# First expert stage: blocks of 256 tokens instead of 128 for what lies beyond an expert's fixed slots

### Which function is being tuned?

```python
def swiglu(h, w1, w3, w2):
    return (jax.nn.silu(h @ w1) * (h @ w3)) @ w2

def moe_swiglu(h, router_w, router_b, w1, w3, w2):
    logits = (h @ router_w).astype(jnp.float32) + router_b.astype(jnp.float32)
    top_logit, top_idx = lax.top_k(logits, TOP_K)
    top_p = jax.nn.softmax(top_logit, axis=-1)
    gates = jnp.einsum('btk,btke->bte', top_p,
                       jax.nn.one_hot(top_idx, N_EXPERTS, dtype=jnp.float32)).astype(h.dtype)
    y = jnp.zeros_like(h)
    for e in range(N_EXPERTS):
        y = y + gates[..., e:e + 1] * swiglu(h, w1[e], w3[e], w2[e])
    return y
...
            channel_mixer = lambda t, e=e: moe_swiglu(t, moe_router_w[e], moe_router_b[e],
                                                     moe_w1[e], moe_w3[e], moe_w2[e])
...
        x = layer_norm(DN_ALPHA * x + gt2 * channel_mixer(x * (1.0 + sc2) + sh2), ln_g[i, 1], ln_b[i, 1])
```

### Which lines change?

A block beyond the fixed slots has 256 columns instead of 128, and there are at most six instead of eight. Its tokens are gathered as two times 128 rows, turned into columns through four banks of the result memory without a wait between them, and copied out in four parts; the result takes four banks instead of three, and is turned back through four banks, again without a wait in between. The region of DRAM for these blocks grows from 1,024 to 1,536 rows, and so does the filling of it with zeros in an earlier stage. The eight fixed blocks are computed as before.

```diff
-        k.hier_out_d, k.moe_out_d = scratch("hier_out", [47 * 64, D]), scratch("moe_out", [8 * 152 + 8 * 128, D])
+        k.hier_out_d, k.moe_out_d = scratch("hier_out", [47 * 64, D]), scratch("moe_out", [8 * 152 + 6 * 256, D])
...
-                    for rows, n in ((k.hier_out_d[32 * 64:47 * 64, :], 15), (k.moe_out_d[8 * 152:8 * 152 + 8 * 128, :], 16)):
+                    for rows, n in ((k.hier_out_d[32 * 64:47 * 64, :], 15), (k.moe_out_d[8 * 152:8 * 152 + 6 * 256, :], 24)):
...
-    BO, TO = 128, 64
+    BO, TO, OB = 256, 128, 6
...
-        r = Routing(k, keep, "moe", E, B, BO, 8, 8, 0, False, (64, 35), (T, 64), k.moe_out_d)
+        r = Routing(k, keep, "moe", E, B, BO, OB, 8, 0, False, (64, 43), (T, TO), k.moe_out_d)
...
-            xg = sb("xg", [T, 2, D], stack=blocks)
+            xg = sb("xg", [TO, 2, D], stack=blocks)
...
-            th, hT = sb("th", [P, 2, B], stack=blocks), sb("hT", [P, FC, B], stack=blocks)
-            outT, yb = sb("outT", [P, 3, 3 * B], stack=blocks), sb("yb", [T, 2, D], stack=blocks)
+            th, hT = sb("th", [P, 2, BO], stack=blocks), sb("hT", [P, FC, BO], stack=blocks)
+            outT, yb = sb("outT", [P, 4, 512], stack=blocks), sb("yb", [TO, 2, D], stack=blocks)
+            xt_over = xt[:, :, :, :].rearrange("p a c n -> p (a c n)")[:, 0:KC * BO].rearrange("p (c n) -> p c n", c=KC)
...
-            def out_columns(o, width):
-                return k.ps[:, 4 + o // 3, o % 3 * B:o % 3 * B + width]
+            def out_columns(o):
+                return k.ps[:, 4 + o // 3, o % 3 * B:o % 3 * B + B]
+
+            def over_columns(o):
+                return k.ps[:, 4 + o // 2, o % 2 * BO:o % 2 * BO + BO]
...
-                        pool.wait_ge(x_ps, i * 6 + 3 * (E + odd + 1))
+                        pool.wait_ge(x_ps, i * 8 + (3 * E + 4 * odd + 4))
...
+                    def turn_x_over(n):
+                        for c in (2 * n, 2 * n + 1):
+                            for a in range(2):
+                                at = c % 2 * BO + a * TO
+                                mm = pe.transpose(k.ps[:, n, at:at + TO], xg[:, a, c * P:(c + 1) * P], k.square("ident"))
+                        return mm
+
+                    def turn_y_over(n):
+                        a, j = n // 2, n % 2
+                        for q in range(4):
+                            o = 4 * j + q
+                            at = o % 2 * BO + a * TO
+                            mm = pe.transpose(k.ps[:, n, q * P:(q + 1) * P], outT[:, o // 2, at:at + TO], k.square("ident"))
+                        return mm
+
...
+                    def down_over(f, slot):
+                        for o in range(KC):
+                            at = f % 4 * D + o * P
+                            mm = pe.matmul(over_columns(o), wb[:, slot, at:at + P], hT[:, f, :],
+                                           start=f == 0 and o % 2 == 0, stop=f == FC - 1 and o % 2 == 1)
                         return mm
...
-                        for n in range(3):
-                            turn_x(*ROUNDS[n], T=TO).then_inc(x_ps, 1)
-                            pe.wait_ge(xt_ready, i * 6 + (3 * b + n + 1))
-                            pe.sem_inc(k.passed.sem, 1)
+                        for n in range(4):
+                            turn_x_over(n).then_inc(x_ps, 1)
+                        pe.wait_ge(xt_ready, i * 8 + (3 * E + 4 * odd + 4))
+                        pe.sem_inc(k.passed.sem, 1)
...
-                                half_hidden(f, q, 2 * q + f % 2, xt[:, 0, :, 0:BO], n % RING_M, BO).then_inc(signal, 1)
+                                half_hidden(f, 2 * q + f % 2, xt_over, n % RING_M, BO).then_inc(signal, 1)
...
-                            mm = down(f, n % RING_M, BO)
+                            mm = down_over(f, n % RING_M)
...
-                            turn_y(n, TO).then_inc(y_ps, 1)
-                            pe.wait_ge(y_taken, i * 8 + (4 * b + n + 1))
-                            pe.sem_inc(k.passed.sem, 1)
+                            turn_y_over(n).then_inc(y_ps, 1)
+                        pe.wait_ge(y_taken, i * 8 + (4 * b + 4))
+                        pe.sem_inc(k.passed.sem, 1)
...
+                    def take_out_over():
+                        act.activation(outT[:, 0:2, :], k.ps[:, 4:6, :], ACT.Copy)
+                        return act.activation(outT[:, 2:4, :], k.ps[:, 6:8, :], ACT.Copy)
...
+                    def take_y_over(n):
+                        a, j = n // 2, n % 2
+                        return act.activation(yb[:, a, j * 512:(j + 1) * 512], k.ps[:, n, :], ACT.Copy)
...
-                        take_out().then_inc(out_taken, 1)
+                        take_out_over().then_inc(out_taken, 1)
...
-                            take_y(n, TO).then_inc(y_taken, 1)
+                            take_y_over(n).then_inc(y_taken, 1)
...
-                                          yb[0:TO, a, :]).then_inc(over_stored, 16)
+                                          yb[:, a, :]).then_inc(over_stored, 16)
...
+                    def take_x_over(n):
+                        return dve.tensor_copy(xt_over[:, 2 * n:2 * n + 2, :],
+                                               k.ps[:, n, :].rearrange("p (c n) -> p c n", n=BO))
...
-                        for n in range(3):
-                            dve.wait_ge(x_ps, i * 6 + (3 * b + n + 1))
-                            take_x(n, 0, BO).then_inc(xt_ready, 1)
+                        for n in range(4):
+                            dve.wait_ge(x_ps, i * 8 + (3 * E + 4 * odd + n + 1))
+                            take_x_over(n).then_inc(xt_ready, 1)
```

More of the change, by code:

```diff
@@ L2577, in gather_block @@
                     pool.indirect_dma_start(
-                        out=xg[:, a, :], out_offset=None, in_=rows_d,
+                        out=xg[0:T, a, :], out_offset=None, in_=rows_d,
                         in_offset=bass.IndirectOffsetOnAxis(ap=r.slot_token[:, 2 * b + a:2 * b + a + 1],
@@ L2639, in _, with turn_x @@
                 def _(pe):
-                    def turn_x(lo, hi, T=T):
+                    def turn_x(lo, hi):
                         for c in range(lo, hi):
@@ L2646, in turn_x, with turn_y @@
                         return mm
-                    def turn_y(n, T=T):
+                    def turn_x_over(n):
[11 more added lines that the diff above has]
+                        return mm
+                    def turn_y(n):
                         a, j = n // 2, n % 2
@@ L2655, in turn_y, with half_hidden @@
                         return mm
-                    def half_hidden(f, q, bank, xs, slot, width=B):
+                    def half_hidden(f, bank, xs, slot, width=B):
                         n = SLABS[f // 4] * P
@@ L2663, in half_hidden, with down @@
                         return mm
-                    def down(f, slot, width=B):
+                    def down(f, slot):
                         for o in range(KC):
                             at = f % 4 * D + o * P
-                            mm = pe.matmul(out_columns(o, width), wb[:, slot, at:at + P], hT[:, f, 0:width],
+                            mm = pe.matmul(out_columns(o), wb[:, slot, at:at + P], hT[:, f, 0:B],
                                            start=f == 0 and o % 3 == 0, stop=f == FC - 1 and (o % 3 == 2 or o == KC - 1))
+                        return mm
+                    def down_over(f, slot):
[3 more added lines that the diff above has]
+                                           start=f == 0 and o % 2 == 0, stop=f == FC - 1 and o % 2 == 1)
                         return mm
@@ L2703, in _ @@
                                 slot = piece(b, piece_of(f, q))
-                                half_hidden(f, q, 2 * q + u % 2, xt[:, b % 2, :, :], slot).then_inc(signal, 1)
+                                half_hidden(f, 2 * q + u % 2, xt[:, b % 2, :, :], slot).then_inc(signal, 1)
                             if b and 1 <= f < 5:
@@ L2763, in take_out, with take_y @@
                     def take_out():
-                        act.activation(outT[:, 0:2, :], k.ps[:, 4:6, 0:3 * B], ACT.Copy)
+                        act.activation(outT[:, 0:2, 0:3 * B], k.ps[:, 4:6, 0:3 * B], ACT.Copy)
                         return act.activation(outT[:, 2, 0:2 * B], k.ps[:, 6, 0:2 * B], ACT.Copy)
-                    def take_y(n, T=T):
+                    def take_out_over():
+                        act.activation(outT[:, 0:2, :], k.ps[:, 4:6, :], ACT.Copy)
+                        return act.activation(outT[:, 2:4, :], k.ps[:, 6:8, :], ACT.Copy)
+                    def take_y(n):
                         a, j = n // 2, n % 2
                         return act.activation(yb[0:T, a, j * 512:(j + 1) * 512], k.ps[0:T, 7, :], ACT.Copy)
+                    def take_y_over(n):
+                        a, j = n // 2, n % 2
+                        return act.activation(yb[:, a, j * 512:(j + 1) * 512], k.ps[:, n, :], ACT.Copy)
                     def store_rounds(b, n):
```

(11 more changed lines are left out.)

### Where does the old version spend its time?

The page is one execution under the profiler, slowest core; times in us unless marked ns, Lnnn a source line. Parts: engine busy times, 40 slices in busy tenths (PEclk is TensorE's granted clock), DMA queues, the critical chain, the costliest instruction groups (busy, mean ns, idle before and its releaser), DMA issues. The chain is left out here.

```text
span 3616.5 us, 61255 instructions
## 1 busy us (share of the span) xinstructions
PE 3026.8 (84%) x27367; PEld 2066.2 (57%) x27367; DVE 1090.3 (30%) x1777; ACT 554.4 (15%) x1010; POOL 181.1 (5%) x139
## 2 busy tenths in 40 slices
PE   3999478888887999997699999986698866976884
PEld 0454268888723444444599999986243634543542
DVE  0401378877552010236311111011301743110112
ACT  0000234333121000001200100000201531000001
POOL 0000011111110000000100000000000000000000
PEclk9999599999978999997799999988799887999997
DMA  8421321111131624530577777762221005999994
GB/s 348 141 74 58 99 70 52 52 52 52 44 118 53 153 70 133 208 135 33 193 261 275 237 267 276 268 213 94 94 70 64 1 1 221 394 427 426 426 427 189
DMA packets 246712, 612.21 MB, mean 169 GB/s; under 512 B 27188, under 2 KB 136278, under 8 KB 230968
## 3 DMA queue, kind: packets, MB, share of 16 engines
q1 hardware_dynamic: 217704, 522.93, 39.3%
q10 hardware_dynamic: 15968, 54.41, 3.9%
q0 software_dynamic: 12784, 30.99, 3.1%
HBM read 565.64 MB, written 42.63 MB: 168 GB/s over the span
## 5 line engine op out<-in xcount | busy, mean ns | idle before, releaser
L2661 PE MATMUL ps<-moe_xt,moe_wb 128*128 128x152 f32 (+1 forms) x3520 | 456.4, 292 | 2.3 <-DVE moe_xt L2823 2.3
L2661 PEld LDWEIGHTS ps<-moe_xt,moe_wb 128*128 128x128 f32 x3520 | 451.7, 193 | 2.8 <-issue 2.0
L1620 PE MATMUL ps<-ffn_h,ffn_wb 128*128 128x512 f32 x704 | 304.4, 595 | 15.5 <-PEq L1515 15.5
L2339 PE MATMUL ps<-hier_wb,hier_xt 128*64 128x256 f32 x2048 | 244.1, 395 | 72.3 <-DMA hier_wb<-in_expert_w_up 35.1
L2339 PEld LDWEIGHTS ps<-hier_wb,hier_xt 128*64 128x64 f32 x2048 | 162.3, 142 | 165.2 <-issue 68.8
L1620 PEld LDWEIGHTS ps<-ffn_h,ffn_wb 128*128 128x128 f32 x704 | 134.5, 191 | 185.4 <-issue 185.4
L2668 PE MATMUL ps<-moe_hT,moe_wb 128*128 128x152 f32 (+1 forms) x1760 | 227.2, 290 | 0.0
L2668 PEld LDWEIGHTS ps<-moe_hT,moe_wb 128*128 128x128 f32 x1760 | 222.7, 190 | 0.0
L834 PE MATMUL ps<-AT,X 64*64 64x64 f32 x4608 | 162.4, 227 | 45.5 <-DVE X L1126 29.2
L834 PEld LDWEIGHTS ps<-AT,X 64*64 64x64 f32 x4608 | 152.4, 141 | 58.6 <-DVE X L1126 33.2
L1689 PE MATMUL ps<-ffn_g,ffn_wd 128*128 128x512 f32 x352 | 153.0, 598 | 2.6 <-PEq L1583 2.6
(11 more groups left out here) (477 smaller groups left out, 3859.5 us busy)
## 6 DMA issues: line engine op xcount, KB each, us to landing
moe_wb<-in_moe_w SPq DMA_DIRECT2D x60, 2048.0 KB, 10.3
hier_wb<-in_expert_w_gate SPq DMA_DIRECT2D x32, 2048.0 KB, 36.6
hier_wb<-in_expert_w_up SPq DMA_DIRECT2D x32, 2048.0 KB, 36.9
hier_wb<-in_expert_w_down SPq DMA_DIRECT2D x32, 2048.0 KB, 38.4
moe_wb<-in_moe_w SPq DMA_DIRECT2D x30, 1536.0 KB, 8.0
wb_ada<-in_ada_w SPq DMA_DIRECT2D x8, 3072.0 KB, 18.7
ada_late<-in_ada_w ACTq DMA_DIRECT2D x8, 3072.0 KB, 9.6
ffn_wb<-in_ffn_w SPq DMA_DIRECT2D x22, 1024.0 KB, 7.8
```

The lines of the kernel that those rows point to most:

```text
L1620: mm = pe.matmul(k.ps[:, bank + q, :], wb[:, j, q, c, o * P:(o + 1) * P], h[:, c, :], start=c == 0, stop=c == KC - 1)
L2339: mm = pe.matmul(k.ps[both_halves(a), bank, 0:256], xs[:, c, :], wb[:, slot, at:at + 256], start=c == 0, stop=c == KC - 1)
L2661: mm = pe.matmul(k.ps[:, bank, 0:width], wb[:, slot, at:at + P], xs[:, c, :], start=c == 0, stop=c == KC - 1)
```

### What were the times without the change?

| what | value |
|---|---|
| time, median of 3 runs | 3620.21 us (3614.24 to 3620.54) |
| the profiled execution's own time | 3618.36 us |
| its span in the profile | 3616.5 us |
| PE busy | 3026.8 us (84% of the span) |
| weight loads on PE | 2066.2 us (57%) |
| DVE, ACT, POOL busy | 1090.3, 554.4, 181.1 us |
| mean granted clock of PE, share of full speed | 0.916 |
| read from and written to HBM | 565.64 and 42.63 MB |

### What was expected?

TensorE was taken to set the pace where the change acts. One block of about 125 us replacing two of 149 us together gives 24 us less, 3596 us; the range, covering two experts' blocks too, was 3588 to 3727 us.

### What happened to the run time?

Run time went down by 0.56%.

The changed kernel takes 3596.86 us (median of 6 runs, 3590.53 to 3601.48); the kernel before, timed beside it, takes 3615.12 us over its 6 runs. The ratio is 0.9944 with a 95% interval of 0.993 to 0.9958: about 20 us less by the ratio, 18.3 us by the medians. The profiled execution's span is 3595.5 us, against 3616.5 us.

The account below looks back on a forecast made before the run.

Parts of the forecast that it names:

- Whose blocks they are: Blocks beyond the fixed slots: one expert with more than 280 tokens owns both, so one block replaces two, 24 us less.
- the other case: Two experts with 153 to 280 tokens each keep two blocks: 101 us added, about 3721 us; chance of slower 0.44.
- The products: Gate, up and further products of a block of 256: same 528 records, twice the columns, 114 us instead of 61.9.
- The turning: Turning and copying around a block's products: four banks without waits save perhaps 2 us, leaving about 125 us a block.
- The end of the loop: Behind the last block: no term of its own; nothing else in the diff was held worth more than a few us.
- The time: Whole kernel: 149 - 125 = 24 us less, about 3596 us; chance of faster by over 0.2% 0.53.

### Why the total came out as forecast and two of its terms did not

The main cause of the shorter time is in the blocks beyond the fixed slots: from the first turning of tokens into columns to the last store they take 124.04 us instead of 148.60. One expert holds 281 to 408 tokens, so two blocks of 128 became one of 256, and that block turns its tokens and results through four banks without waiting in between. The two parts are of similar size. With the larger block alone, waits kept between the turns, this stretch takes 133.18 us (15.4 less), and the kernel 0.9967 of the time before. With the turning through four banks alone, at 128 tokens, it takes 136.06 us (12.5 less), and the kernel 0.9969. Together they give 24.6 us and not the sum of 27.9, as the turning saves 12.5 us in two blocks and only 9.1 in one. Behind the blocks the change gives 5.7 us back, so that the stage gains about 19 us; the kernel measured 0.9944 of the time before (0.993 to 0.9958).

- **Whose blocks they are.** The forecast could not tell this from the profile and held one crowded expert for slightly likelier than two. One it is: the kernel after has 352 gate and up records of 256 columns, which is one block. That this case came was in part luck, and the reason given for it, a shift that raises one expert's score for all tokens, was not tested. The price for the other case, two blocks of 256 at about 3721 us, was 10 us high: with a second, empty block forced to run the kernel took 3710.8 us, in one run.
- **The products.** For the 528 matmul records of a block of 256, half the cost of records of 512 columns was forecast, 114 us, and 114.24 us were measured. Two blocks of 128 had taken 61.67 and 61.93 us: 9.4 us of the gain are here.
- **The turning.** This step failed, though its sum came out. "Four banks without waits save perhaps 2 us of turning" was too small: they save 9.1 us a block at 256 tokens (133.18 against 124.04, of which 1.5 lie in the products, 115.76 against 114.24), and 5.9 to 6.7 us at 128 (68.70 and 67.36 us a block against 74.55 and 74.05, of which 0.55 and 1.07 lie in the products). The other error hid it: the 12.6 us around the products of a block of 128 were carried over to a block with twice the tokens, and with the waits kept these are 133.18 - 115.76 = 17.4 us there. So 12.6 - 2 = 10.6 us were forecast and 4.76 + 5.04 = 9.8 measured. That the two errors nearly cancel is luck.
- **The end of the loop.** The forecast put nothing for the stretch between the last store and the summing up of the stage's rows, and it grew from 13.10 to 18.84 us. TensorE's sequencer holds it: of the loop's branches behind the last block three are long (4.90, 6.13 and 4.75 us) where two were before (4.63 and 4.71). The one more goes with the second block of the pair, which no longer runs and is jumped over. With a second block forced to run there are again two, and the stretch is 12.60 us; with the loop cut from three pairs to one it is 6.32 us, and the kernel takes 3582.28 us, 0.9913 of the time before. The larger store, which lands in 4.3 us, does not explain it: with the second block forced it is as large.
- **The time.** 24 us less than 3620.21 us were forecast; about 19 us less were seen in the stage, and the kernel before itself measured 3615.12 us beside the changed one. That 3596 us met 3596.86 us so closely is luck in this: a gain too large was taken from a start too high.

The Trainium skill, in "Runtime: NRT & Kernel Launch", section "Instruction fetch mechanics", says that a taken branch to code outside the part that an engine holds waits for a DMA fetch of that code. The trace fits this in part. During the 6.13 us branch behind the last block of the kernel after, nothing but two packets of code moves, as the DMA view of that stretch shows (the busy share in tenths over 40 slices of it; packets, MB; then for the queue the share of 16 engines).

```profile
DMA  0007000000000000000000004000000000000000
...
DMA packets 2, 0.03 MB, mean 5 GB/s; under 512 B 0, under 2 KB 0, under 8 KB 0
...
q8 instruction: 2, 0.03, 2.9%
```

But the second packet has moved by about 3.8 us of the 6.13, and what fills the rest is not shown; nor does the view say for which engine a packet is. Why the third round of the same loop jumps in 0.2 us is not shown either. That the skipped rounds cost the time is shown by the kernel whose loop runs one pair; the fetch as the reason is not shown.

### What carries over to other kernels?

When work comes in blocks counted at run time, find out first how the counts fall: the kernel with a second block forced took 3710.8 us in its one run, so with two experts that need a block each this change would have cost about 98 us against the 3612.75 us that the kernel before took beside it. Split the cost around a block's products into what grows with its tokens and what does not, before it is carried over to another size. And look behind the last block: here the rounds of the loop that did nothing cost 12.5 us for two skipped pairs, with TensorE's sequencer the last to get through.

### What did the runs show of the hardware that was not expected?

The same branch can differ a hundredfold by engine, and between rounds. Behind the last block of the kernel after, ScalarE's sequencer took 0.04 to 0.06 us for each branch of the loop. TensorE's took, in this order, 4.90 us for the jump over the second block, 0.25 for the return to the loop's start, 0.43 for the jump over the first block, 6.13 again for the second, 4.75 for the return, and 0.08 to 0.24 us for all that followed. In the kernel before it was the first return and the jump over the first block that were long, while the jump over the second took 0.24 us. So one branch can be short first and long later; what decides it is not shown.

Between two blocks the granted clock of TensorE fell, and the turning without waits changed when. In these views the columns are the stretch, its length, busy us of PE, PE's weight loads, DVE, ACT and POOL, then the granted clock, DMA share and GB/s. The kernel before, around the first turns and products of its second block:

```profile
2429.00:2432.00 3.00, 1.72 (x12) 1.43 (x12) 0.56 (x1) 0.00 (x0) 0.00 (x0) 0.50 0.68 142
2432.00:2436.00 4.00, 2.40 (x13) 2.25 (x13) 0.98 (x2) 0.00 (x0) 0.00 (x0) 0.50 0.12 25
2436.00:2440.00 4.00, 4.00 (x21) 4.00 (x21) 0.29 (x1) 0.28 (x1) 0.00 (x0) 0.51 0.01 4
2440.00:2444.00 4.00, 4.00 (x38) 4.00 (x38) 0.57 (x2) 0.28 (x1) 0.00 (x0) 1.00 0.00 0
```

The kernel with four banks at 128 tokens, from the copy of the first block's sums on:

```profile
2416.00:2420.00 4.00, 2.16 (x19) 1.73 (x17) 0.00 (x0) 2.93 (x6) 0.00 (x0) 1.00 0.89 283
2420.00:2424.00 4.00, 1.73 (x21) 1.65 (x22) 1.42 (x4) 0.19 (x1) 0.00 (x0) 1.00 1.00 342
2424.00:2428.00 4.00, 4.00 (x24) 4.00 (x23) 0.29 (x1) 0.28 (x1) 0.00 (x0) 0.58 0.08 24
2428.00:2432.00 4.00, 4.00 (x38) 4.00 (x38) 0.58 (x2) 0.28 (x1) 0.00 (x0) 1.00 0.00 0
```

And the kernel with a second block of 256, at the turns and first products of that block:

```profile
2476.00:2479.00 3.00, 1.72 (x16) 1.48 (x14) 2.48 (x4) 0.00 (x0) 0.00 (x0) 1.00 0.92 367
2479.00:2481.00 2.00, 1.68 (x8) 1.53 (x9) 0.00 (x0) 0.00 (x0) 0.00 (x0) 1.00 0.01 2
```

With the waits, the second block's tokens were turned at half the clock (1.2 GHz), and its products ran at it until about 2440 us. Without them the clock was still full (2.4 GHz) while the results and the second block's tokens were turned, and the row behind that, the first 4 us of its products, has a mean of 0.58. In the kernel with two blocks of 256 it stayed full in both rows. That fits the products of the two blocks of 128, which took 61.12 and 60.86 us with the four banks and 61.67 and 61.93 before: 1.6 of the 12.5 us that the turning gave. How much of the rest is clock and how much is waiting was not split.
